# Head 0's first key, query and gate products from weights that carry the input scale, with the shift added afterwards

**Profiler page.** One profiled execution on the slowest core, in us unless ns is written; L12 is line 12 of the kernel. 1 busy time (PEld: TensorE's weight loads), 2 busy tenths in 40 slices (PEclk: granted clock), 3 DMA queues, 4 the chain that ended last, 5 costly groups with the idle time before them and its releaser, 6 DMA issues.

```text
span 822.1 us, 14784 instructions; the slowest of 8 cores (818.7 to 822.1 us)
## 1 busy us (share of the span) xinstructions
PE 772.1 (94%) x4555; PEld 424.8 (52%) x4640; DVE 440.6 (54%) x747; ACT 413.0 (50%) x891; POOL 324.8 (40%) x415
## 2 busy tenths in 40 slices
PE   0488999999999999999999999999999999999997
PEld 0345656775766666655544445544444444444443
DVE  2247767787877879754524659951111111111676
ACT  6487576778667776876536663321111111111444
POOL 5024425842763467056613366524243412211000
PEclk9999999999999999999999999999999999999999
DMA  8999572225214312751057041001334122210596
GB/s 222 171 228 180 93 118 49 40 41 102 40 28 86 70 27 47 123 103 26 16 103 180 1 69 35 1 26 41 89 78 103 60 42 51 52 52 1 185 300 231
DMA packets 50075, 72.11 MB, mean 88 GB/s; under 512 B 36560, under 2 KB 36688, under 8 KB 48592
## 3 DMA queue, kind: packets, MB, share of 16 engines
q0 software_dynamic: 5760, 29.62, 20.9%
q1 hardware_dynamic: 44096, 41.29, 18.9%
q10 hardware_dynamic: 144, 0.26, 0.1%
HBM read 84.00 MB, written 8.40 MB: 112 GB/s over the span
## 4 chain that ended last, share of the span: by engine, by line
PE 88%; DMA 6%; ACT 2%; issue 1%; DVE 1%; POOL 1%; SPq 0%; ACTq 0%; DVEq 0%; POOLq 0%
PE ps L357 60%; PE ps L527 10%; PE ps L668 7%; PE ps L570 7%; DMA sb_wm<-wm 4%; DMA sb_xs<-x 3%; PE ps L587 2%; PE ps L634 2%; PE ps L757 1%; PE ps L469 1%; ACT sb_junk L807 1%; PE ps L418 0%; DVE sb_xb L1137 0%; POOL sb_wm L1474 0%; DVE sb_rtmp L1190 0%
## 5 line engine op out<-in xcount | busy, mean ns | idle before, releaser
L1434 DVE TENSOR_TENSOR sb_sga<-ps,sb_sga 128x512 f32<-128x512 f32 x32 | 22.1, 692 | 178.0 <-ACT sb_sgb L1098 178.0
L357 PE MATMUL ps<-sb_hxT,sb_w4s 128*128 128x512 bf16 x502 | 115.0, 379 | 0.5
L1097 ACT ACTIVATE sb_sga<-ps 128x512 f32<-128x512 f32 x32 | 19.1, 597 | 179.2 <-PE ps L357 179.2
L1633 POOL TENSOR_TENSOR sb_mT<-sb_sga,sb_sgb 128x512 bf16<-128x512 f32 x32 | 40.4, 1262 | 158.1 <-DVE sb_sgb L1435 158.1
L527 PE MATMUL ps<-sb_hxT,sb_wh 128*128 128x512 bf16 x361 | 86.6, 379 | 0.8
L357 PEld LDWEIGHTS ps<-sb_hxT,sb_w4s 128*128 128x128 bf16 x512 | 50.0, 98 | 60.2
L1498 POOL TENSOR_TENSOR sb_qfb<-sb_q,sb_qdec 128x256 bf16<-128x256 bf16 x64 | 43.0, 672 | 79.0 <-DVE sb_kS L1228 57.9
L1484 POOL TENSOR_TENSOR sb_k<-sb_rtmp 128x512 bf16<-128x512 f32 x32 | 41.3, 1309 | 82.6 <-DVE sb_rtmp L1190 82.6
L570 PE MATMUL ps<-sb_hxT,sb_wh 128*128 128x512 bf16 x246 | 62.2, 379 | 0.5
L357 PE MATMUL ps<-sb_wh,sb_hxT 128*128 128x256 bf16 x512 | 61.6, 275 | 0.4
L357 PE MATMUL ps<-sb_yaT,sb_w4s 128*128 128x512 bf16 x251 | 59.9, 379 | 0.3
(11 more groups left out here) (164 smaller groups left out, 1427.3 us busy)
## 6 DMA issues: line engine op xcount, KB each, us to landing
sb_xs<-x SPq DMA_DIRECT2D x32, 512.0 KB, 7.8
sb_wh<-wh POOLq DMA_DIRECT2D x16, 512.0 KB, 9.5
sb_w4s<-w POOLq DMA_DIRECT2D x8, 1024.0 KB, 9.5
y<-sb_xs SPq DMA_DIRECT2D x15, 512.0 KB, 3.8
sb_wm<-wm POOLq DMA_DIRECT2D x12, 512.0 KB, 20.0
sb_wst<-wout SPq DMA_DIRECT2D x8, 512.0 KB, 7.0
sb_wU<-wB POOLq DMA_DIRECT2D x1, 2048.0 KB, 16.6
sb_wV<-wB POOLq DMA_DIRECT2D x1, 2048.0 KB, 15.4
```

Source lines behind the costliest of these rows:

```text
L357: last = pe.matmul(out, l, r, start=(i == 0), stop=(i == len(pairs) - 1))
L1633: pool.tensor_tensor(out=mT[:, dtile, tb * 512:(tb + 1) * 512], in0=sga[n % 2][:], in1=sgb[n % 2][:], op=ALU.add).then_inc(m_done.sem, 1)
```

**Timings so far.**

| | us |
|---|---|
| median of the runs before | 823.47 |
| lowest of the runs before | 822.31 |
| the profiled execution's own time | 823.87 |
| span of the profiled execution (slowest of eight cores) | 822.1 |
| PE busy (94% of the span) | 772.1 |
| DVE busy (54%) | 440.6 |
| ACT busy (50%) | 413.0 |
| POOL busy (40%) | 324.8 |

**Reference program.**

```python
def ada_modulation(cond, w_mod, b_mod):
    m = jax.nn.silu(cond) @ w_mod + b_mod
    return jnp.split(m, 3, axis=-1)
...
        sh_x, sc_x, gt_x = ada_modulation(c[:, None, :], w_mod[l], b_mod[l])
        sh_c, sc_c, gt_c = ada_modulation(c_ctx[None, None, :], w_mod[l], b_mod[l])
        hx = rms_norm(x, norm_g[l]) * (1.0 + sc_x) + sh_x
        hc = rms_norm(ctx, norm_g[l]) * (1.0 + sc_c) + sh_c
...
        px = split_columns(hx @ w_in[l])      # q, k, v, z_a, u, v_g, z_b, g_a, g_b
        out_x = mixer_branches(px, True, s_f, s_b, ...)
...
    qh, kh = axial_rope(qh), axial_rope(kh)
    ret_f = retention_scan(qh, kh, vh, lg_f, state_f, True)
    ret_b = retention_scan(qh[:, :, ::-1], kh[:, :, ::-1], vh[:, :, ::-1], lg_b, state_b, False)[:, :, ::-1]
    y_a = head_group_norm(ret_f + ret_b, ret_norm_g).astype(dtype) * jax.nn.silu(z_a)
    y_b = chunk_spatial_gating(u, v_g, mlp_ln_g, mlp_ln_b, mlp_ws, mlp_bs) * jax.nn.silu(z_b)
    merged = jax.nn.sigmoid(g_a) * (y_a @ w_proj_a) + jax.nn.sigmoid(g_b) * (y_b @ w_proj_b)
    return merged @ w_out
```

**Patch.** The order of the modulation columns in the transferred pieces is changed: `wm[0]` to `wm[3]` now hold the scale of two feature tiles each and `wm[4]` to `wm[7]` the shift, where each piece held scale and shift of one. The first 1024 rows are transposed row tile by row tile and copied unscaled into `xnT`. For these rows head 0's k, q and z (the gate) use weights `wkq` and `wz`, which are the weights times the scale; the products go as fp32 into `raw` and `zst`. The part of the shift is a matrix-vector product with the unscaled weights (`pe_bias`), added where the rotation or the SiLU reads the rows. `hxT` of these rows is made once the shift is there, from `xnT`, for the value product and the other heads. Ten matmuls whose result is not used stand ahead of the first modulation product. Of head 0's z the four products of blocks 0 and 1 move from the backward sweep into the start; q of blocks 2 and 3 moves from the start into the backward sweep (`pe_fill0`). The later row tiles are issued when `wm[6]` has landed, where it was when the product of `wm[5]` was done, and they use nine buffers in another order; the weights of z are transferred ahead of `wm[4]`, and `wm[4]` to `wm[7]` reuse the buffers of the first four.

```diff
     qk_units = [(h, b, s) for h, b in hb for s in "kq"]
-    rope_units = [(0, 0, "k"), (0, 1, "k"), (0, 0, "q"), (0, 1, "q")] + qk_units[4:]
+    raw_units = [(0, 0, "k"), (0, 0, "q"), (0, 1, "k"), (0, 1, "q")]
...
+    rope_units = [(0, 0, "k"), (0, 1, "k"), (0, 0, "q"), (0, 2, "k"), (0, 1, "q"), (0, 3, "k"), (0, 2, "q"),
+                  (0, 3, "q")] + qk_units[8:]
     rope_halves = [u + (f,) for u in rope_units for f in range(2)]
 
-    hx_dve = {0: (0, 2, 4, 6), 2: (4, 5), 3: (0, 1, 4, 5), 4: (0, 1, 4, 5)}
+    hx_dve = {2: (0, 1, 4, 5), 3: (0, 1, 4, 5), 4: (0, 1, 4, 5)}
+    x_slot = list(range(8)) + [0, 1, 2, 3, 4, 8, 0, 1, 2, 3]
+    x_after = {8: 0, 9: 1, 10: 2, 11: 3, 12: 4, 13: 7, 14: 8, 15: 9, 16: 10, 17: 11}
+    x_stats = list(range(8)) + list(range(8, NTC, 2))
+    raw_slot = {(0, 0, "k"): 0, (0, 1, "k"): 1, (0, 0, "q"): 2, (0, 1, "q"): 3}
     vhalves = [(h, b, j) for h, b in hb for j in range(2)]
 
...
+    def pe_xtk(pe, t):
+
+        if t == 0:
...
+        pe.wait_ge(xb_done.sem, xb_done[t])
+        for kt in range(8):
+            last = pe.transpose(psb(t)[:, kt * 128:(kt + 1) * 128], xb[t][:, kt * 128:(kt + 1) * 128], ident[:])
         last.then_inc(xtk_done.sem, 1)
+
+    def pe_warm(pe):
+
+        pe.wait_ge(xn_done.sem, xn_done[5])
+        for i in range(10):
+            pe.matmul(ps[0][:], ident[:], xnT[:, 0, 0:512], start=True, stop=True)
...
+    def pe_xtr(pe, t):
+
+        b = t // 4
+        if t == 8:
+            pe.wait_ge(raw_out.sem, raw_out[11])
+            pe.wait_ge(ab_done.sem, ab_done["bias"])
+        elif t in (12, 16):
+            pe_hx(pe, b - 1, 0)
+            pe_hx(pe, b - 1, 1)
+        pe.wait_ge(xb_done.sem, xb_done[t])
+        for kt in range(8):
...
+            at += t % 4 * 128
+            tr = pe.transpose(psb(bank)[:, at:at + 128], xb[t % 8][:, kt * 128:(kt + 1) * 128], ident[:])
+            if kt % 4 == 3 and t in (11, 15, 17):
+                tr.then_inc(xtr_done.sem, 1)
...
+        pe.wait_ge(ab_done.sem, ab_done["weights", kt // 2])
         for b, s in ((0, "k"), (0, "q"), (1, "k")):
             w = 1 if s == "k" else 0
...
+                last = pe.matmul(ps[pair_bank(0, b, s) + half][:], wkq[:, w, kt, half * 128:(half + 1) * 128],
+                                 xnT[:, kt, b * 512:(b + 1) * 512], start=(kt == 0), stop=(kt == 7))
             if kt == 7:
                 last.then_inc(qk_mm.sem, 1)
...
+        pe.matmul(ps[6][:], wkq[:, 0, kt, 0:128], xnT[:, kt, 512:1024], start=(kt == 0), stop=(kt == 7))
+
+    def pe_q1(pe):
+
+        pe.wait_ge(raw_out.sem, raw_out[0])
+        group(pe, ps[0][:], [(wkq[:, 0, kt, 128:256], xnT[:, kt, 512:1024]) for kt in range(8)]).then_inc(qk_mm.sem, 1)
+
+    def pe_zraw(pe, t):
+
+        dt, tb = divmod(t, 2)
+        if t == 0:
+            pe.wait_ge(ab_done.sem, ab_done["wz"])
+        pe.wait_ge(raw_out.sem, raw_out[t + 1])
+        group(pe, ps[t + 1][:], [(wz[:, kt, dt * 128:(dt + 1) * 128], xnT[:, kt, tb * 512:(tb + 1) * 512])
+                                 for kt in range(8)]).then_inc(z_mm.sem, 1)
+
+    def pe_bias(pe):
+
+        pe.wait_ge(ab_done.sem, ab_done["shift", 7])
+        for i in range(6):
+            w, half = (1, 0, 3)[i // 2], i % 2
+            last = group(pe, ps[7][:, 32 + i:33 + i],
+                         [(wh[:, w, kt, half * 128:(half + 1) * 128], bcb[:, kt:kt + 1]) for kt in range(8)])
+        last.then_inc(mod_mm.sem, 1)
+
+    def pe_k0(pe, b):
+
...
+            pe_hx(pe, b, i)
             for half in range(2):
...
+                if i == 0 and b == 2:
+                    pe.wait_ge(v_out.sem, v_out[0, 0, half])
+                elif i == 0:
+                    pe.wait_ge(rope_mul.sem, rope_mul[0, 2, "k", 1])
...
         if b == 0:
             pe.wait_ge(d_wh[2].sem, d_wh[2][0])
+            pe.wait_ge(ab_done.sem, ab_done["rows", 7])
...
 
+    def pe_fill0(pe, n, i):
+
+        if i == 0:
+            if n == 0:
+                pe.wait_ge(rope_mul.sem, rope_mul[0, 3, "k", 1])
+            elif n in (2, 3):
+                pe.wait_ge(ctx_out.sem, ctx_out[0, n - 2])
+            elif n == 4:
+                pe.wait_ge(rope_mul.sem, rope_mul[0, 2, "q", 1])
+            elif n == 6:
+                pe.wait_ge(rope_mul.sem, rope_mul[0, 3, "q", 1])
+        if n < 4:
+            w, half, b = 0, n % 2, 2 + n // 2
+        else:
+            w, half, b = 3, n // 2 - 2, 2 + n % 2
+        for kt in range(4 * i, 4 * i + 4):
+            last = pe.matmul(ps[n % 4][:], wh[:, w, kt, half * 128:(half + 1) * 128], hxT[:, kt, b * 512:(b + 1) * 512],
+                             start=(kt == 0), stop=(kt == 7))
+        if i == 1 and n >= 4:
+            last.then_inc(z_mm.sem, 1)
+        elif i == 1 and half == 1:
+            last.then_inc(qk_mm.sem, 1)
+
     def pe_back(pe, h):
 
-        pe_z(pe, h, 0, 0)
-        pe_z(pe, h, 0, 1)
...
             last.then_inc(u_mm.sem, 1)
 
     def pe_start(pe):
+        for t in range(8):
+            pe_xtk(pe, t)
+        pe_warm(pe)
         pe_mod(pe, 0)
-        pe_xtk(pe, 0)
-        for kt in range(8):
-            if kt < 7:
-                pe_mod(pe, kt + 1)
-            pe_first(pe, kt)
-        pe_pair0(pe, 1, "q")
+        pe_first(pe, 0)
+        for j in range(1, 4):
+            pe_mod(pe, j)
+            pe_first(pe, 2 * j - 1)
+            pe_first(pe, 2 * j)
+        pe_first(pe, 7)
+        pe_q1(pe)
+        pe_zraw(pe, 0)
+        pe_mod(pe, 4)
+        pe_zraw(pe, 1)
+        pe_mod(pe, 5)
+        pe_zraw(pe, 2)
+        pe_zraw(pe, 3)
+        pe_mod(pe, 6)
+        pe_mod(pe, 7)
+        pe_bias(pe)
         pe_v0(pe, 0)
-        pe_xtr(pe, 2, 0)
-        pe_v0(pe, 1)
-        pe_xtr(pe, 2, 1)
-        pe_pair0(pe, 2, "k")
-        pe_pair0(pe, 2, "q")
+        pe_v0(pe, 1, [0])
+        for t in range(8, 12):
+            pe_xtr(pe, t)
+        pe_v0(pe, 1, [1])
+        pe_k0(pe, 2)
         pe_v0(pe, 2, [0])
-        pe_xtr(pe, 3, 0)
-        pe_xtr(pe, 3, 1)
+        for t in range(12, 16):
+            pe_xtr(pe, t)
         pe_v0(pe, 2, [1])
-        pe_pair0(pe, 3, "k")
-        pe_pair0(pe, 3, "q")
+        pe_k0(pe, 3)
         pe_v0(pe, 3, [0])
-        pe_xtr(pe, 4, 0)
-        pe_xtr(pe, 4, 1)
+        for t in range(16, 18):
+            pe_xtr(pe, t)
         pe_v0(pe, 3, [1])
         pe_ctx0(pe, 0)
         pe_ctx0(pe, 1)
...
+        for i in range(12):
+            act_raw(act, i)
+        act_sq(act, 8)
+        act_sq(act, 9)
+        act_root(act, 8)
         act_v(act, 0, 0, 0)
         act_v(act, 0, 0, 1)
...
+        if zn < 4:
+            dt, tb = divmod(zn, 2)
+            act.wait_ge(ab_done.sem, ab_done["bias"])
+            act.wait_ge(raw_out.sem, raw_out[8 + zn])
+            act.activation(out=yaT[:, dt, tb * 512:(tb + 1) * 512], in_=zst[:, zn, :], func=AF.Silu,
+                           bias=kqz[:, 4 + dt:5 + dt]).then_inc(z_out.sem, 1)
...
+        if h == 0:
+            act_z0(act, zn)
+            return
...
+    def dve_xn(dve, t):
+
+        dve.wait_ge(xtk_done.sem, xtk_done[t])
+        dve.tensor_copy(out=xnT[:, :, t * 128:(t + 1) * 128],
+                        in_=psb(t)[:].rearrange("p (a b) -> p a b", a=8)).then_inc(xn_done.sem, 1)
+
...
+    def dve_scale(dve, j):
 
         dve.wait_ge(mod_mm.sem, mod_mm[j])
...
+        if j == 0:
+            dve.wait_ge(b1_done.sem, b1_done[0])
+        for kt in (2 * j, 2 * j + 1):
+            last = dve.scalar_tensor_tensor(out=acol[:, :, kt], in0=ps[7][:, 2 * kt:2 * kt + 2],
+                                            scalar=b1col[:, kt:kt + 1],
+                                            in1=colv[:, 24 + kt:25 + kt].broadcast_to([128, 2]), op0=ALU.add,
+                                            op1=ALU.mult)
+        last.then_inc(ab_done.sem, 1)
+        if j == 0:
+            dve.wait_ge(d_wh[1].sem, d_wh[1][0])
+            dve.wait_ge(d_wh[0].sem, d_wh[0][0])
+        dve.wait_ge(ab_done.sem, ab_done["scale", j])
+        for kt in (2 * j, 2 * j + 1):
+            last = dve.tensor_scalar(out=wkq[:, :, kt, :], in0=wh[:, 0:2, kt, :], scalar1=acol[:, 0, kt:kt + 1],
+                                     scalar2=None, op0=ALU.mult)
+        last.then_inc(ab_done.sem, 1)
+
+    def dve_wz(dve):
+
+        dve.wait_ge(d_wh[3].sem, d_wh[3][0])
+        for kt in range(8):
+            last = dve.tensor_scalar(out=wz[:, kt, :], in0=wh[:, 3, kt, :], scalar1=acol[:, 0, kt:kt + 1],
+                                     scalar2=None, op0=ALU.mult)
+        last.then_inc(ab_done.sem, 1)
+
+    def dve_shift(dve, j):
+
+        dve.wait_ge(mod_mm.sem, mod_mm[j])
+        for half in range(2):
+            kt = 2 * (j - 4) + half
+            at = 4 * j + 2 * half
+            dve.tensor_scalar(out=bcb[:, kt:kt + 1], in0=ps[7][:, at:at + 1], scalar1=colv[:, kt:kt + 1], scalar2=None,
+                              op0=ALU.add)
```

(200 more changed lines are left out.)

149 lines of the change are left out of this document (53 added, 96 removed).

**Predicted.** The prediction took TensorE to set the end, with only its idle time in the first 100 us to win or lose: about 7 us gained less 2 us for later rows, 5 us off 823.5, so 818.5 us, range 812 to 825.

**Effect.** Run time went up by 3.1%.

The changed kernel took 848.21 us (median of four runs, lowest 847.27) where the kernel before took 822.89 us in the same comparison. The ratio is 1.0307 with a 95% interval of 1.0284 to 1.033: slower by 3%.

What follows compares the result with a forecast made beforehand.

Steps and rivals of the forecast that it cites:

- The expected gain: TensorE in the first 100 us: about 7 us of matmuls moved into waits.
- four groups of gate products: Gate products of 1024 rows, four groups of eight matmuls, 7.2 us, were to fill TensorE's wait for the shift.
- the first products end near 44 us: Start: k, q and z matmuls of the first half end near 44 us, fourth piece landed about 39.7 us.
- the last shift piece: Start: piece 7 lands near 55 us, as the z weights stand ahead of the shift pieces, at 3.05 us a piece.
- the sum: Whole kernel: about 7 us of matmuls moved into waits, less 2 us for later rows, 5 us off 823.5.
- TensorE, once fed, hardly pauses: Behind the start TensorE is busy 19.79 of 20 us, so only its idle time in the first 100 us can change.
- its strongest way to the other side: Row tiles 14 to 17 wait for buffers, four more rotation halves load the sweep's vector engine, TensorE waits: about 827 us.
- row tiles 8 to 11 come 2 to 3 us later: Start: rows 8 to 11, ready at 66.01 us before, come 2 to 3 us later, with waits around the value products.
- Moving q of blocks 2 and 3 into the sweep: Backward sweep: q moved in pays back what z gave up, nothing won there.

**Why the prediction was wrong.**

The prediction was 818.5 us, and 848.2 us were measured. Point by point:

**The expected gain was there, at first.** The prediction said that with the scales first, four groups of gate products (7.2 us) fill the wait for the shift. They do: the gate products ran from 51.5 to 59.3 us, ahead of the last shift piece, and at 60 us TensorE had been busy for 37.9 us where it was 25.2 us in the kernel before (4.2 us of it for the ten matmuls without a use). The estimate that the first products end near 44 us was nearly 8 us too early: the last of them, q of block 1, ran at 49.7 us for 1.9 us. It took the arrivals of the old order, but the changed kernel issues the first weights when row tile 4 has landed and not row tile 2, at 16.3 us and not at 12.0 us, and the fourth piece was used at 44.8 us where 39.7 us was assumed. Likewise the last shift piece was used at 60.6 us, where 55 us was assumed.

**Main cause: the last transposes of k were delayed by transfers that no term of the sum had.** The prediction held that TensorE, once fed, hardly pauses, so that only its waits in the first 100 us can be won or lost. That step failed, for some 14 of the 23.7 us that the change costs by the median span of four cores (25.3 us by the time of the slowest core). The change also moves the issue of four transfers with the modulation weights of the output gate. They went out at 102.2 to 105.2 us, together with the last two transposes of k for head 0, which landed 15.1 and 24.0 us after their issue and not 2.5 us. TensorE stood still for 14.45 us ahead of the backward sweep's first chunk and then ran some 6 us at half clock. With one wait more, which holds these four pieces back until the transposes have landed, the kernel was 9.7 and 9.5 us above the kernel before on two chips, and no longer 23.7 us; the transposes landed in 2.5 us again and the stall was gone. With two of the four pieces ahead of that wait the later transpose landed in 11.1 to 15.0 us, and the time rose by 1.4 us. As its strongest way to the other side the prediction named late row tiles and a busier vector engine, at 827 us. Part of that came true. Of 10.2 us of waits for row tiles 4.9 us were for tiles 14 to 17, but these stood behind rotations on the vector engine and not for want of buffers; the busier vector engine in the sweep is the last point below. The collision of transfers was not among the ways named.

**Second cause: the vector engine ahead of the row tiles.** The prediction had row tiles 8 to 11 come 2 to 3 us later than the 66.0 us of the kernel before. Tile 11 was transposed at 78.6 us, 12.6 us later. That step of the sum looked at transfers alone. The rotation of k can't begin before the shift is known (63.7 us, where it began at 55.1 us), the row tiles stand behind it on the vector engine, and it reads both its tensors from SBUF now and is held up by GpSimd's additions: 0.75 and 1.76 us for the two multiplications of a half, 0.68 and 0.68 us before. With the gate pieces held back and GpSimd's additions for these rows left out, the time fell by 5.1 us more (829.5 to 824.5 us). Issuing the row tiles two pieces earlier changed nothing (828.8 beside 828.6 us), and taking two of the four tiles ahead of the rotation made it 2.6 us slower (831.2 beside 828.6 us). TensorE also lost clock in these waits: it was granted 0.65 between 70 and 80 us, and sixteen matmuls at 79.36 us took 3.62 us where sixteen of the same form took 1.91 us at 92.35 us.

**Moving q of blocks 2 and 3 into the sweep cost 1.4 us, where the prediction had nothing.** The matmuls balance, as it said: q pays back what the gate product gave up. But with the gate pieces held back the sweep up to the first scores took 19.3 us on each of four cores, where it was 17.8 us. On one of them two waits of TensorE, 0.61 us for the update of the state and 0.44 us for a product of the rotation, make up 1.05 us of it. Both are waits for the vector engine, which got four halves of rotations more there.

**What stays open.** Of the 23.7 us some 14 belong to the late transposes and some 5 to the held-up rotation. The last 4.5 us, between the kernel without additions and the kernel before, lie in two places. By the medians of these four cores the context products still began at 100.0 us where it was 96.5 us, and the sweep took the 1.4 us more; from the first scores on both kernels need 697.9 us. Why 3.5 us are left ahead of the context products was not tried; the later shift (the bias was added at 61.3 us even there) and the half clock in the waits for row tiles are candidates that were only argued.

The Trainium skill, page "DMA: Bandwidth & Descriptors", section "Queues, rings and completion order", says that each DMA engine alternates between the queues it has work for, packet by packet. The trace agrees: between 112 and 124 us the changed kernel moved 585 packets of the transposes and 571 of the weights, one for one. Ahead of that it was 303 beside 126 (106 to 109 us); that the weights' queue had less to offer there is a guess. Two transposes are 1088 packets, 68 for each of 16 engines, and six transfers of 512 KB are 864, or 54 for each engine. Between 103.6 and 127.6 us the 864 took 84.8% of 24 us on 16 engines, so 0.38 us each, and the 1088 took 11.4%, so 0.04 us each. If the second transpose ends with the last weights, that makes 54 times 0.38 and 68 times 0.04 us, some 23 us (an estimate); 24.0 us were measured. With two transfers ahead, 288 packets of 0.58 us each, the same sum gives some 13 us (an estimate); 15.0 us were measured on that core.

The Trainium skill, page "SBUF — State Buffer", section "Who interferes with whom", says that the vector engine shares one pair of SBUF ports with GpSimd, as a lock that is held for a whole instruction. The trace agrees: the multiplication took 1.76 us in place of 0.75 us where both inputs lie in SBUF and an addition of GpSimd ran beside it, and 0.68 us with an input in PSUM. In the kernel with the gate pieces held back, one that began at 64.31 us, under an addition from 63.87 to 65.51 us, ended at 66.06 us, 0.55 us behind the addition, as if it had run only then. The normalization of two row tiles, which has one tensor as input, was held up as well (2.41 us, and 1.42 us without the additions).

**What to carry to other kernels.**

A change of buffers changes more than its own stage: for every transfer that reuses a buffer, ask when its new wait ends, what stands ahead of it on the engine that issues it, and what small transfer with a reader behind it is issued at that moment. Before a forecast is written, list the transfers whose issue moves, and not only the matmuls that move. A result that is copied from PSUM to SBUF frees a bank, but each later operation of the vector engine on it, with a second input in SBUF, may then be held up by GpSimd: here it more than doubled, and it stood ahead of the tiles that TensorE was waiting for.

**What the runs showed of the hardware.**

- A transpose by DMA of 128 KB, with no weight transfer around it, landed in 2.4 to 5.3 us, in most cases 2.5 us. With two weight transfers of 512 KB issued around it the later of a pair took 11.1 to 15.0 us, with six of them 19.7 to 25.6 us. About half of the delay was there with two.
- While transposes and weight transfers were both under way, their packets went through in nearly equal numbers (585 and 571 between 112 and 124 us), though a weight packet took 0.38 us and one of a transpose 0.04 us.
- A multiplication of two SBUF tensors (128x512, fp32) on the vector engine took 0.74 us alone and 1.75 us when GpSimd added two SBUF tensors beside it; with one input in PSUM it took 0.68 us beside such an addition and 0.69 us alone. GpSimd's addition took 1.65 us beside the first kind and 1.27 us later on.
- In the 14.45 us without work TensorE's granted clock fell: it was 0.68 on average between 116 and 120 us and 0.50, half its clock, between 120 and 132 us. It was back at full clock only at about 135 us, after some 6 us of matmuls: four of them took 1.91 us at first and 1.03 us then.
